# Keys in token order by GpSimd, transposes of 64 queries, sums by a column of ones, and score matmuls ordered by head, then block

## The diff under test

Values are stored as 130 columns to a pair instead of 128: a one, head 0, head 1, a one. The product with the values of a head takes 65 columns, and the sum of the row is the product with the ones; ScalarE's `accum_out` is gone. There is one key buffer now, and GpSimd copies it for dilations 4 and 1 into token order (1344 and 960 elements a partition). A transpose takes the 64 queries of one block instead of the 128 of two, so there are twice as many, of 64 columns; ScalarE copies those of one block and VectorE those of the other. The four score matmuls of a unit are ordered by head, then block; before by block, then head.

```diff
@@ -44,7 +44,8 @@
-SUM_AT, LOW_AT, OW = PW, PW + 2, PW + 4
+VW = PW + 2
+LOW_AT, OW = VW, VW + 2

...
+            pool.wait_ge(setup_done, 1)
+            for i in range(2):
+                edges = rows[i][:, 0:PAIRS * VW].rearrange("p (a c) -> p a c", c=VW)[:, :, 0:VW:VW - 1]
+                pool.memset(edges, 1.0).then_inc(ones_set, 1)
...
-                act.activation(rows[f % 2][:, to:to + n], bank(c, j)[:, lo:lo + n], ACT.Silu if is_own(j) else ACT.Copy,
-                               scale=rstd[j % 2][:, NH:]).then_inc(taken[c], 1)
+                out, have = rows[f % 2][:, to:to + n], bank(c, j)[:, lo:lo + n]
+                if not is_own(j):
+                    by_pair = rows[f % 2][:, 0:PAIRS * VW].rearrange("p (a c) -> p a c", c=VW)
+                    out, have = by_pair[:, to // PW:(to + n) // PW, 1:1 + PW], have.rearrange("p (a c) -> p a c", c=PW)
+                act.activation(out, have, ACT.Silu if is_own(j) else ACT.Copy, scale=rstd[j % 2][:, NH:]).then_inc(taken[c], 1)
...
+FROM_4, KEYS_4 = HALO - 4 * REACH, (QUARTERS - 1) * QB[4] + KB[4]
+FROM_1, KEYS_1 = HALO - REACH, (BLOCKS[1] - 1) * REACH + KB[1]
...
-    def keys(self, rows, half):
+    def keys(self, k_16, k_4, k_1, half):
         n = self.blocks[half]
         if self.dil == 16:
-            return rows[:, n * WJ:(n + 1) * WJ]
+            return k_16[:, n * WJ:(n + 1) * WJ]
         if self.dil == 4:
             m, rho = divmod(n, 4)
-            at = HALO // LANES - REACH // 4 + QB[4] // 4 * m
-            return rows.rearrange("p (s r j) -> p r j s", s=4, r=4)[:, rho, at:at + KB[4] // 4, :]
-        at = (HALO - REACH) // LANES + 4 * n
-        return rows.rearrange("p (l j) -> p j l", l=LANES)[:, at:at + KB[1] // LANES, :]
+            return k_4[:, rho, m * QB[4]:m * QB[4] + KB[4]]
+        return k_1[:, n * REACH:n * REACH + KB[1]]
...
-        rows = have.rearrange("(i r) c -> i r c", r=4)
-        for m in range(QUARTERS):
-            at = HALO // 4 - REACH + QB[4] * m
-            loads += [(v_low[:, 4 * m:4 * m + 4, :], rows[at:at + P]),
-                      (v_high[0:KB[4] - P, 4 * m:4 * m + 4, :], rows[at + P:at + KB[4]])]
+
+        for at, n, to in ((0, P, v_low), (P, KB[4] - P, v_high)):
+            rows = bass.AP(have.tensor, have.offset + (FROM_4 + 4 * at) * VW, [[4 * VW, n], [4 * QB[4] * VW, QUARTERS], [1, 4 * VW]])
+            loads.append((to[0:n].rearrange("p (m r) c -> p m (r c)", r=4), rows))
...
-        k_t, q_t = [sb(f"k{i}", [P, WIN]) for i in range(2)], [sb(f"q{i}", [P, OWN]) for i in range(2)]
+        k_t, k_4, k_1 = sb("k", [P, WIN]), sb("k_4", [P, 4, KEYS_4]), sb("k_1", [P, KEYS_1])
+        q_t = [sb(f"q{i}", [P, OWN]) for i in range(2)]
         q_packed = {dil: sb(f"q_packed{dil}", [P, BLOCKS[dil], HD]) for dil in DILS[:2]}
         raw, mask, bias = sb("raw", [P, 2, RAW_W]), sb("mask", [P, BIAS_W]), sb("bias", [P, 2, BIAS_W])
-        v_low, v_high = ([sb(f"{n}{d}", [P, BLOCKS[DILS[d]], PW]) for d in range(n_d)] for n in ("v_low", "v_high"))
+        v_low, v_high = ([sb(f"{n}{d}", [P, BLOCKS[DILS[d]], VW]) for d in range(n_d)] for n in ("v_low", "v_high"))
         o = [sb(f"o{d}", [P, GROUP, OW]) for d in range(n_d)]
         p = [sb(f"p{i}", [P, STEP, 2, KB[1]]) for i in range(RING)]
-        p_low = [sb(f"p_low{i}", [P, STEP, 2, P]) for i in range(TURNED)]
-        p_high = [sb(f"p_high{i}", [P, STEP, 2, P]) for i in range(TURNED)]
+        p_t = [[sb(f"p_t{half}{i}", [P, 2, STEP, 2, HD]) for i in range(TURNED)] for half in range(2)]
         w_raw = sb("w_raw", [P, D // 2])
         ps_s = [[core.ps(st, f"a_ps_s{i}{e}") for e in range(2)] for i in range(2)]
-        ps_low, ps_high = core.ps(st, "a_ps_low"), core.ps(st, "a_ps_high")
+        ps_t = [core.ps(st, f"a_ps_t{half}") for half in range(2)]
...
+                    for d in range(1, n_d):
+                        sp.wait_ge(packed[d], pair + 1)
+                    sp.wait_ge(scored, pair * PAIR_STEPS + GROUP_STEPS)
                     load_keys(pair + 1)
...
+                if d == 2:
+                    pool.tensor_copy(k_1[:].rearrange("p (j l) -> p j l", l=LANES), k_t[:].rearrange("p (l j) -> p j l", l=LANES)[
+                        :, FROM_1 // LANES:(FROM_1 + KEYS_1) // LANES, :]).then_inc(packed[2], 1)
+                    return
...
+                    pool.wait_ge(k_in, 16 * (pair + 1))
+                    pool.tensor_copy(k_4[:].rearrange("p r (j s) -> p r j s", s=4), k_t[:].rearrange("p (s r j) -> p r j s", s=4, r=4)[
+                        :, :, FROM_4 // LANES:FROM_4 // LANES + KEYS_4 // 4, :])
...
             def score(q):
                 pair, b = pair_of(q), pair_of(q) % 2
                 if q % PAIR_STEPS == 0:
-                    pe.wait_ge(k_in[b], 16 * (pair // 2 + 1))
+                    pe.wait_ge(k_in, 16 * (pair + 1))
                     pe.wait_ge(q_in[b], 16 * (pair // 2 + 1))
                 if q % PAIR_STEPS < GROUP_STEPS:
                     pe.wait_ge(packed[0], pair * GROUP_STEPS + q % PAIR_STEPS + 1)
                 if q % PAIR_STEPS == GROUP_STEPS:
                     pe.wait_ge(packed[1], pair + 1)
+                if q % PAIR_STEPS == 2 * GROUP_STEPS:
+                    pe.wait_ge(packed[2], pair + 1)
                 if q >= 2:
                     pe.wait_ge(biased, turns_before[q - 1])
                 for i, u in enumerate(units[q]):
-                    for half in range(2):
-                        n = u.blocks[half]
-                        for e in range(2):
-                            rows = slice(HD * e, HD * (e + 1))
+                    for e in range(2):
+                        rows = slice(HD * e, HD * (e + 1))
+                        for half in range(2):
+                            n = u.blocks[half]
                             query = q_t[b][rows, n * HD:(n + 1) * HD] if u.dil == 1 else q_packed[u.dil][rows, n, :]
                             ins = pe.matmul(ps_s[q % 2][e][half * HD:(half + 1) * HD, 2 * P * i:2 * P * i + u.w],
-                                            query, u.keys(k_t[b][rows, :], half), start=True, stop=True)
+                                            query, u.keys(k_t[rows], k_4[rows], k_1[rows], half), start=True, stop=True)
                 ins.then_inc(scored, 1)
 
             def turn_p(q):
                 pe.wait_ge(exp_done, q + 1)
                 if q:
-                    pe.wait_ge(low_copied, q)
-                    pe.wait_ge(high_copied, q)
+                    for copied in half_copied:
+                        pe.wait_ge(copied, q)
+                else:
+                    pe.wait_ge(cleared, 2)
                 for i, u in enumerate(units[q]):
                     for e in range(2):
-                        at = slice((2 * i + e) * P, (2 * i + e + 1) * P)
-                        pe.transpose(ps_low[:, at], p[q % RING][:, i, e, 0:P], core.ident[:])
-                        ins = pe.transpose(ps_high[0:u.w - P, at], p[q % RING][:, i, e, P:u.w], core.ident[:])
+                        for part, keys in enumerate((slice(0, P), slice(P, u.w))):
+                            for half in range(2):
+                                rows, at = slice(half * HD, (half + 1) * HD), ((part * STEP + i) * 2 + e) * HD
+                                ins = pe.transpose(ps_t[half][0:keys.stop - keys.start, at:at + HD],
+                                                   p[q % RING][rows, i, e, keys], core.ident[rows, rows])
                 ins.then_inc(p_turned, 1)
 
             def weigh(q):
                 d = units[q][0].d
                 if q % GROUP_STEPS == 0:
                     pe.wait_ge(v_in[d], 16 * n_loads[d] * (pair_of(q) + 1))
-                pe.wait_ge(low_copied, q + 1)
-                pe.wait_ge(high_copied, q + 1)
+                for copied in half_copied:
+                    pe.wait_ge(copied, q + 1)
                 if q >= 2:
                     pe.wait_ge(o_copied[q % 2], q // 2)
                 halves = [slice(half * HD, (half + 1) * HD) for half in range(2)]
                 for i, u in enumerate(units[q]):
                     for e in range(2):
-                        head = slice(e * HD, (e + 1) * HD)
-                        for part, (have, values) in enumerate(((p_low, v_low), (p_high, v_high))):
+                        head = slice(e * (HD + 1), (e + 1) * (HD + 1))
+                        for part, values in enumerate((v_low, v_high)):
                             for half, cols in enumerate(halves):
-                                ins = pe.matmul(ps_o[q % 2][cols, i * PW + e * HD:i * PW + (e + 1) * HD], have[q % TURNED][:, i, e, cols],
+                                ins = pe.matmul(ps_o[q % 2][cols, i * VW + e * (HD + 1):i * VW + (e + 1) * (HD + 1)], p_t[half][q % TURNED][:, part, i, e, :],
                                                 values[d][:, u.blocks[half], head], start=(part == 0), stop=(part == 1))
                 ins.then_inc(pv_done, 1)
 
...
```

(63 more changed lines are left out.)

## The computation

```python
PATTERNS = ((128, 1), (512, 4), (2048, 16))
...
    s = jnp.einsum('brnqhd,brnkhd->brnhqk', qb, kb, preferred_element_type=jnp.float32) * scale + bias
    s = jnp.where(mask[:, None], s, NEG)
    lse = jax.nn.logsumexp(s, axis=-1)
    p = jnp.exp(s - lse[..., None])
    o = jnp.einsum('brnhqk,brnkhd->brnqhd', p.astype(vb.dtype), vb, preferred_element_type=jnp.float32)
...
    wts = jax.nn.softmax(jnp.stack(lses), axis=0)
    attn = jnp.einsum('pbsh,pbshd->bshd', wts, jnp.stack(outs))
...
    y = jnp.concatenate([attn, four], axis=-1) @ w_out
    return x + y
```

## Where the time went without the edit

| quantity | before |
|---|---|
| median of 3 runs | 1098.99 us |
| lowest and highest | 1098.33, 1100.21 us |
| profiled execution, time | 1095.18 us |
| profiled execution, span of the slowest core | 1093.4 us (8 cores: 1082.3 to 1093.4) |
| TensorE matmul busy | 1022.7 us (94%) |
| VectorE busy | 451.6 us (41%) |
| ScalarE busy | 472.5 us (43%) |
| GpSimd busy | 130.7 us (12%) |
| DMA | 183.47 MB, mean 168 GB/s |

### Profiler output for the unedited kernel

The page is one execution under the profiler, slowest core; times in us unless marked ns, Lnnn a source line. Parts: engine busy times, 40 slices in busy tenths (PEclk is TensorE's granted clock), DMA queues, the critical chain, the costliest instruction groups (busy, mean ns, idle before and its releaser), DMA issues.

```text
span 1093.4 us, 20207 instructions; the slowest of 8 cores (1082.3 to 1093.4 us)
## 1 busy us (share of the span) xinstructions
PE 1022.7 (94%) x7954; PEld 837.4 (77%) x7954; DVE 451.6 (41%) x1389; ACT 472.5 (43%) x1272; POOL 130.7 (12%) x191
## 2 busy tenths in 40 slices
PE   4999999999999999999799899988999999984998
PEld 2788888888888888888677689886767666753786
DVE  4632323223232323136534321025666666646761
ACT  5433323322233233226645432136778777753330
POOL 0000000000000000001033232115332233200000
PEclk9999999999999999999899997887999999996999
DMA  7645354443542342455866655439798799747642
GB/s 224 176 153 162 94 152 134 134 138 98 180 137 80 123 156 90 130 175 157 243 201 215 200 169 130 111 112 250 218 234 226 205 246 240 205 108 254 234 154 67
DMA packets 134414, 183.47 MB, mean 168 GB/s; under 512 B 12599, under 2 KB 98679, under 8 KB 132472
## 3 DMA queue, kind: packets, MB, share of 16 engines
q1 hardware_dynamic: 127408, 161.20, 50.4%
q0 software_dynamic: 6912, 20.98, 6.5%
HBM read 131.38 MB, written 50.77 MB: 167 GB/s over the span
## 4 chain that ended last, share of the span: by engine, by line
PE 76%; DMA 7%; ACT 7%; DVE 6%; issue 3%; SPq 1%; POOL 0%; DVEq 0%; ACTq 0%; POOLq 0%
PE p_ps L561 49%; PE out_ps_y L1521 6%; PE a_ps_s L1258 5%; PE a_ps_o L1288 4%; ACT a_p L1315 3%; PE p_ps_f L605 3%; PE a_ps_low L1270 3%; DMA p_stage<-w_in 3%; PE a_ps_high L1271 2%; PE p_ps_t L575 2%; DVE p_w_lo L900 2%; DVE p_x_lo L850 1%; PE p_ps_f L589 1%; ACT p_x_hi L690 1%; DMA a_w_raw<-w_out 1%
## 5 line engine op out<-in xcount | busy, mean ns | idle before, releaser
L561 PE MATMUL p_ps<-p_w_hi,p_x_hi 128*128 128x512 f32 (+1 forms) x1016 | 375.8, 370 | 20.5 <-DVE p_w_lo L900 19.2
L561 PE MATMUL p_ps<-p_w_lo,p_x_hi 128*128 128x512 f32 (+1 forms) x1016 | 369.3, 363 | 0.0
L561 PE MATMUL p_ps<-p_w_hi,p_x_lo 128*128 128x512 f32 (+1 forms) x1016 | 368.7, 363 | 0.0
L561 PEld LDWEIGHTS p_ps<-p_w_hi,p_x_hi 128*128 128x128 f32 x1016 | 197.0, 194 | 55.7 <-issue 23.4
L561 PEld LDWEIGHTS p_ps<-p_w_hi,p_x_lo 128*128 128x128 f32 x1016 | 196.4, 193 | 29.8
L561 PEld LDWEIGHTS p_ps<-p_w_lo,p_x_hi 128*128 128x128 f32 x1016 | 197.0, 194 | 27.5
L1315 ACT ACTIVATE a_p<-a_p,a_o 128x180 f32<-128x180 f32 (+1 forms) x276 | 120.1, 436 | 58.2 <-DVE a_o L1366 58.2
L703 ACT ACTIVATE p_head_rows<-p_ps 128x512 f32<-128x512 f32 (+1 forms) x58 | 28.4, 490 | 206.2 <-PE p_ps L561 206.2
L863 DVE TENSOR_REDUCE p_sums<-p_head_rows 128x12 f32<-128x768 f32 x30 | 28.6, 953 | 187.2 <-ACT p_head_rows L703 186.9
L850 DVE TENSOR_TENSOR p_x_lo<-p_x_t,p_x_hi 128x1024 fp32r<-128x1024 f32 x39 | 47.7, 1222 | 132.2 <-ACT p_x_hi L690 131.9
L741 ACT ACTIVATE p_rows<-p_ps,p_rstd 128x512 f32<-128x512 f32 (+1 forms) x66 | 37.0, 572 | 142.6 <-PE p_ps L561 78.5
(11 more groups left out here) (120 smaller groups left out, 1291.0 us busy)
## 6 DMA issues: line engine op xcount, KB each, us to landing
p_x_t<-x_t SPq DMA_DIRECT2D x39, 512.0 KB, 4.6
p_x_rows<-x_rows SPq DMA_DIRECT2D x39, 512.0 KB, 5.4
p_stage<-w_in SPq DMA_DIRECT2D x20, 512.0 KB, 6.7
a_k<-scratch_k SPq DMA_DIRECT2D x6, 1440.0 KB, 10.5
scratch_k<-p_head_rows SPq DMA_DIRECT2D x22, 384.0 KB, 3.2
out_o<-scratch_o SPq DMA_DIRECT2D x21, 396.0 KB, 5.3
scratch_g<-p_g_out POOLq DMA_DIRECT2D x32, 256.0 KB, 3.0
a_v_low<-scratch_v SPq DMA_DIRECT2D x6, 1024.0 KB
```

The lines of the kernel that those rows point to most:

```text
L561: ins = pe.matmul(bank(c, j)[:, 0:WIDTH[c]], a[s][:, k, :], b[:, k, chunk(c)], start=(k == 0 and n == 0), stop=(k == KC - 1 and n == 2))
```

## Timing with the edit

The kernel now needs 0.51% more time.

The change makes the kernel a little slower: the ratio of the changed kernel to the kernel before is 1.0051, with a 95% interval of 1.0032 to 1.007. On the median of before of those rounds, 1099.49 us, that is 5.6 us more. Ratios compare only executions in which neither half of the chip was held at a lower clock than the other, and where a profiled execution had cores so held, the stage is read from the others.

A forecast was written before the change was run, and what follows sets the result against it. TensorE was taken to bound attention, busy 56.95 of 60 us. Scores 33 + transposes 8 - 65th value column 1 - GpSimd's first copy 3 = 37 us, of which 28 were kept: 1071 us, range 1053 to 1086.

The forecast's parts named there:

- Scores, keys in token order: Score matmuls of dilations 4 and 1 on TensorE: with contiguous keys both near 0.105 us each, 14 + 19 = 33 us less.
- Order by head, then block: Score matmuls on TensorE: the new order still alternates quarters of the array, so it was given nothing.
- Transposes: TensorE, 1104 of half the columns for 552: even if cost goes by columns, up to 25 us with overlap; 8 counted.
- strongest way to slower: Transposes on TensorE cost 0.11 us each whatever their columns: 61 us more against 33 less, about 1127 us; slower 0.05.
- ScalarE "stays off the path": Attention: ScalarE loses 270 accumulator reads, 50.4 us of records, falls to about 4.4 us an iteration, stays off the path.
- GpSimd's first key copy: Attention, first pair: the first of GpSimd's two key copies holds up dilation 4, costing 3 us.
- "I keep 28 us" of 37: Attention's DMA queues: same bytes would need 250 GB/s over 204 us, holding up values and keys, so 28 us kept.

## Afterwards

### Why the prediction was wrong

I forecast 1071 us, 28 us faster; the kernel became 0.5% slower, 5.6 us (ratio 1.0051, 1.0032 to 1.007). The main cause: TensorE stops 17 times a core in the attention stage for its own next 16 KB of instructions, 35.5 us against 0.7 us before, and the granted clock is half for 62 us against 14. 131 of these 139 stops (8 cores) end exactly at a seam between two blocks of 256 instructions, and the block's packet landed 1.2 to 1.75 us earlier. Taking half of the bytes off the DMA engines, with the same instructions, cut these stops to 11.7 us and the stage from 249.3 to 224.6 us; in the kernel before the same cut moved the stage by 2 us. With the splitting of w_out taken off ScalarE and VectorE as well, the stage took 198.4 us.

- Scores, keys in token order: I took 33 us off TensorE. Right in sum: with the large transposes kept, the stage's work fell by 31.6 us, from 224.5 to 192.9. The price behind it was wrong. I read a row of 16 score records over 0.82 us as 0.103 us a matmul on contiguous keys, but such a row ends with the end of its last record; the records start every 34 to 37 ns, two to a matmul, so 0.07 us. Contiguous scores cost less than I thought, and strided ones too (81 ns a record in a step of dilation 1, 0.16 us a matmul for my 0.22), and the two errors nearly cancel.
- Order by head, then block: I gave it nothing. Right: the strided score records of dilation 1 start every 80 to 81 ns in either order, contiguous ones every 32 to 34.
- Transposes: I counted 8 us of at most 25. Mis-sized: with the large transposes put back the stage held 25.9 us more work (192.9 for 167.0), the most that I thought possible. Transposes of 128 queries start every 117 ns (median over all cores), those of 64 queries every 31 ns, where neighbours use different halves of the array's rows. The Trainium skill, page "TensorEngine Tiling (Array Packing)", section "Key Properties", says that different tiles can load weights and multiply in parallel; the distance of the starts is in line with it, though no run tells the two halves from the smaller size. So the strongest way to slower that I named, 0.11 us whatever the columns, fell too.
- ScalarE "stays off the path": half right. Its accumulator reads are gone, but ScalarE and VectorE still split a piece of w_out (a copy and a subtraction) every second pair of steps or so, ahead of the copies that TensorE waits for. The shorter the rest, the more this shows: 9.2 us of stops before, 13.4 after, 22.3 with half of the bytes taken off. Moved to GpSimd it was 0.2 us, and the stage was 13 us shorter.
- GpSimd's first key copy, 3 us: too much. In the kernel after TensorE waits 0.6 to 1.4 us for the queries that GpSimd packs behind that copy, and has no such wait before.
- "I keep 28 us" of 37, as the bytes would then need 250 GB/s and hold up values and keys: this is the step that failed. The 9 us that I held back for the DMA engines were to cover all that a faster TensorE would run into, and it ran into 63 (41.8 of idle time, 21.3 by the clock). I was right to look at the DMA engines and wrong about who waits for them. Data hardly came late (in the kernel after, a wait for values of at most 1.1 us); what came late was one 16 KB packet of instructions in some 7 us. The stage moved 211 GB/s on average (at most 229 in the windows of 60 us read), against 215 before. I had counted TensorE's instructions by their time and not by their number, and the change does both things wrong at once: 128 instructions a step for 112, and a step of 2.4 us of work for 3.3.
- I had no term for the clock. Idle time and half clock go together: 13.8 and 13.6 us before, 55.6 and 62.1 after.

The balance of the stage: 57.5 us of work less, 41.8 us of idle time more, 21.3 us more by the half clock (42.6 us more of it outside idle time), together 5.6 us more. Work is what is left over in this account, so that it adds up proves nothing; that work comes out alike in the four kernels with the same instructions (165.0 to 167.8 us) speaks for it.

What stays open: the records show when a packet of instructions starts, and not when TensorE asked for it. A packet never started before the seam ahead of it was passed, and started 3.9 us behind it at the median, 2.2 with half of the bytes taken off: so 1.7 us of it went with the bytes, and of the rest it is not shown whether the request came late. A kernel with fewer instructions at the same pace was not run, nor were the order of the scores or ScalarE's accumulator reads put back alone. The stages are compared from one profiled execution of each kernel, not always on the same chip.

### What to carry to other kernels

Count the instructions of the busiest engine as well as their time: where short matmuls start some 30 ns apart and the DMA engines are over 0.8 busy, as here, work taken off TensorE can turn into idle time marked "issue" in the middle of a group, and behind it into half clock. Before trusting a gain on the bounding engine, ask what the other engines do ahead of the copies that it waits for, since a piece of side work that was covered shows as soon as the cover gets shorter. To find out whether a stop without a wait is one for instructions, number the engine's records and see whether the stops end at one and the same place modulo 256. And compare work (stage less idle less half of the half clock outside idle) between versions: it adds up part by part, here 32 and 26 us, even where all times are alike.

### What the runs showed of the hardware that was not expected

- Of TensorE's instructions, one packet of 16 KB came for every 256, in all 272 blocks of the stage on 8 cores, and none started before the block ahead of it had been entered; 3.9 us later at the median, and 2.2 us with half of the bytes taken off.
- TensorE went on 1.3 to 1.6 us after the landing of its 16 KB instruction packet, at seven long stops of one core; the packet itself took 0.95 to 1.3 us there.
- Time at half clock followed idle time almost one to one in eight variants, from 12.4 and 12.4 us to 55.6 and 62.1, and the clock was 1.00 in a window with 1463 short matmul records in 60 us. The Trainium skill, page "TensorE: Matmul & The Clock Gate", section "What's actually happening", says that activity releases the throttle; these numbers agree.
- Transposes of half the rows, alternating between the halves, start every 31 ns, and full ones every 117 ns: twice as many in half the time. Score records of a step on contiguous keys start every 32 to 35 ns, on the strided keys of dilation 1 every 81 ns.
- A third level of the granted clock, 0.81, held whole cores for 109 to 203 us of the dense matmuls ahead of attention in some profiled executions (six cores in the one with the split of w_out on GpSimd).
